# Even layer: key/value weights loaded ahead of the last two token tiles, their transposes behind the first projection tile, their scaling on POOL

### What is the reference?

```python
def rms_norm(x, gain=None):
    y = x * lax.rsqrt(jnp.mean(jnp.square(x), axis=-1, keepdims=True) + EPS)
    return y * gain if gain is not None else y

def attn_delta_mixer(h, pos, w_in, ...):
    aq, ak, av, bqkv, bz, ba, bb = _split(h @ w_in, EVEN_SPLITS)
    ...
    return jnp.concatenate([y_a, y_b], axis=-1) @ w_out

for layer in range(DEPTH):
    x = x + attn_delta_mixer(rms_norm(x, ln_mix_even[i]), ...)   # layer 0; layer 1: retention_mixer
    x = x + hierarchical_moe(rms_norm(x, ln_ffn[layer]), ...)    # 32 experts, top 2
```

### What was edited?

- SP issues the two transfers of c_kv after tile 1, the identity and the gain; tiles 2 and 3 follow behind them and ahead of c_q.
- c_kv is split in four parts of 528 columns (two k each) instead of two; the counts that others wait for are raised by two.
- PE transposes tiles 0 and 1, runs group 0, transposes tiles 2 and 3, and goes on with group 1.
- POOL, no longer DVE, scales tiles 2 and 3.
- ACT and DVE have a new order, which the rows below show.

```diff
--- before.py
+++ after.py
@@ -393,12 +393,12 @@
 
 
         WUQ = ring_r[:, 3, :]
-        E_GDN, E_OUT, E_KVQ = 6, 6 + 4 * GH, 6
+        E_GDN, E_OUT, E_KVQ = 8, 8 + 4 * GH, 8
 
         def kvq_part(i):
-            if i < 2:
-                return c_kv, WU0, slice(i * KT * 132, (i + 1) * KT * 132)
-            return c_q, WUQ, slice((i - 2) * SLOT // 4, (i - 1) * SLOT // 4)
+            if i < 4:
+                return c_kv, WU0, slice(i * KT * 66, (i + 1) * KT * 66)
+            return c_q, WUQ, slice((i - 4) * SLOT // 4, (i - 3) * SLOT // 4)
 
         def split_kvq_act(act, i):
             c, up, a = kvq_part(i)
@@ -455,9 +455,11 @@
                     if n in (0, 2):
                         pe.wait_ge(tr_out_d, KT * (n // 2) + max(k + 1, 2))
                     if n % 4 == 0 and k % 2 == 0:
-                        pe.wait_ge(sg("kvq_lower"), 1 + k // 4 if n == 0 else 3 + k // 2)
+                        pe.wait_ge(sg("kvq_lower"), (1 if n == 0 else 5) + k // 2)
                     mm = split_mm(pe, PB[n][:, 0:width], [a[:, k, t * P:(t + 1) * P] for a in (HTU0, HT_r)], [a[:, k, :] for a in w], k == 0, k == KT - 1)
                 mm.then_inc(sg("a_proj"), 1)
+                if n == 0:
+                    norm_pe(pe, 0, (2, 3))
             pe.wait_ge(sg("a_proj_out"), 4)
             pe.wait_ge(params_in, PARAMS)
             pe.wait_ge(consts_in, 16)
@@ -2643,10 +2645,8 @@
         def _(sp):
             tokens = x[0].rearrange("(t p) d -> p t d", p=P)
             sp.dma_start(X[:, 0, :], tokens[:, 0, :]).then_inc(sg("x_in0"), 16)
-            for t in range(1, NT):
-                sp.dma_start(X[:, t, :], tokens[:, t, :]).then_inc(sg(f"x_in{t}"), 16)
-                if t == 1:
-                    sp.dma_start(ident, const_even[:, 0:P]).then_inc(ident_in, 16)
+            sp.dma_start(X[:, 1, :], tokens[:, 1, :]).then_inc(sg("x_in1"), 16)
+            sp.dma_start(ident, const_even[:, 0:P]).then_inc(ident_in, 16)
             gain_load(sp, 0)
 
             def load(c):
@@ -2668,6 +2668,9 @@
             for c in range(c_moe[0]):
                 if chunks[c]:
                     load(c)
+                if c == c_kv:
+                    for t in (2, 3):
+                        sp.dma_start(X[:, t, :], tokens[:, t, :]).then_inc(sg(f"x_in{t}"), 16)
                 if c == c_q:
                     sp.dma_start(CE[:, P:], const_even[:, P:]).then_inc(consts_in, 16)
                     gain_load(sp, 1)
@@ -2708,7 +2711,12 @@
         def _(pool):
             step = Steps(pool, pool_step)
             step.then(pool.memset(mhalf[:, :], -0.5))
-            norm_pool(pool, 0, step)
+            norm_pool(pool, 0, step, (0, 1))
+            for t in (2, 3):
+                norm_pool(pool, 0, step, (t,))
+                pool.wait_ge(rstd_done, t + 1)
+                pool.wait_ge(xn_done, t)
+                pool.tensor_scalar(XN[:, t, :], X[:, t, :], rstd[:, t:t + 1], None, ALU.mult).then_inc(xn_done, 1)
             pool.wait_ge(w_landed[c_q % RING], landed(c_q))
             for dst, src in ((qk_gain[:, 0:512].rearrange("p (h d) -> p h d", h=AH), q_gain_even[0:1, None, :].to_broadcast([P, AH, ADH])),
                              (qk_gain[:, 512:640].rearrange("p (h d) -> p h d", h=AKV), k_gain_even[0:1, None, :].to_broadcast([P, AKV, ADH])),
@@ -2743,13 +2751,18 @@
         @block.scalar
         def _(act):
             step = Steps(act, act_step)
-            norm_act(act, 0)
-            norm_act_out(act, 0, 0, range(5))
+            for t in (0, 1):
+                square_act(act, 0, t)
+            norm_act_out(act, 0, 0, range(4))
             split_kvq_act(act, 0)
-            norm_act_out(act, 0, 0, range(5, KT))
+            square_act(act, 0, 2)
             split_kvq_act(act, 1)
+            norm_act_out(act, 0, 0, range(4, KT))
+            square_act(act, 0, 3)
+            for i in (2, 3):
+                split_kvq_act(act, i)
             norm_act_out(act, 0, 1)
-            for i in range(2, 6):
+            for i in range(4, 8):
                 split_kvq_act(act, i)
             attn_act(act, step)
             gdn_act(act, step)
@@ -2770,17 +2783,13 @@
         @block.vector
         def _(dve):
             step = Steps(dve, dve_step)
-            for t in range(3):
+            for t in (0, 1):
                 norm_dve(dve, t)
-            norm_dve_out(dve, 0, 0, range(2))
-            norm_dve(dve, 3)
-            norm_dve_out(dve, 0, 0, range(2, 4))
-            split_kvq_dve(dve, 0)
-            norm_dve_out(dve, 0, 0, range(4, 5))
-            split_kvq_dve(dve, 1)
-            norm_dve_out(dve, 0, 0, range(5, KT))
+            for i in range(4):
+                norm_dve_out(dve, 0, 0, (2 * i, 2 * i + 1))
+                split_kvq_dve(dve, i)
             norm_dve_out(dve, 0, 1, range(KT))
-            for i in range(2, 6):
+            for i in range(4, 8):
                 split_kvq_dve(dve, i)
             attn_dve(dve, step)
             gdn_dve(dve, step)
@@ -2796,7 +2805,7 @@
 
         @block.tensor
         def _(pe):
-            norm_pe(pe, 0)
+            norm_pe(pe, 0, (0, 1))
             attn_pe(pe)
             gdn_pe(pe)
             oute_pe(pe)
```

### Where does the old version spend its time?

How to read it: one execution, slowest core, us unless ns; L and a number is a source line. 1 busy time by engine, 2 the same in 40 slices (tenths; PEclk the granted TensorE clock), 3 DMA queues, 4 the chain that set the end, 5 groups by cost and what they waited for, 6 DMA issues and landing times.

```text
span 1690.8 us, 23369 instructions
## 1 busy us (share of the span) xinstructions
PE 1662.2 (98%) x9463; PEld 1071.0 (63%) x9463; DVE 667.3 (39%) x1202; ACT 425.7 (25%) x820; POOL 224.0 (13%) x154
## 2 busy tenths in 40 slices
PE   7999999999999999999999999999999999999998
PEld 6878888744545454546888888888854454545443
DVE  4887864532323333234414123132623332423333
ACT  4576653310111101013342322323511010111110
POOL 1600001000000000002644343442100000000000
PEclk9999999999999999999999999999999999999999
DMA  9420212699999999998222122122499999999997
GB/s 205 105 50 1 64 41 100 284 425 424 427 426 426 428 428 429 427 424 305 74 84 100 50 100 100 50 100 99 185 409 420 427 427 428 427 429 429 427 428 285
DMA packets 70157, 460.68 MB, mean 272 GB/s; under 512 B 5936, under 2 KB 31760, under 8 KB 43824
## 3 DMA queue, kind: packets, MB, share of 16 engines
q1 hardware_dynamic: 69328, 457.01, 66.2%
q0 software_dynamic: 736, 2.34, 1.2%
HBM read 457.24 MB, written 2.10 MB: 272 GB/s over the span
## 4 chain that ended last, share of the span: by engine, by line
PE 91%; DMA 3%; DVE 2%; POOL 1%; ACT 1%; issue 1%; SPq 0%; DVEq 0%; ACTq 0%; POOLq 0%
PE bank L159 30%; PE bank L1822 25%; PE bank L1840 13%; PE bank L1847 7%; PE bank L1796 7%; DMA ring<-in_w_up_dram 1%; DMA ring<-in_w_down_dram 1%; PE bank L2417 1%; PE bank L1831 1%; PE bank L1807 1%; PE bank L1515 1%; PE bank L966 1%; PE bank L953 1%; POOL ring_r L2333 1%; DMA ring<-in_w_in_even_dram 1%
## 5 line engine op out<-in xcount | busy, mean ns | idle before, releaser
L1822 PE MATMUL bank<-ring,SCR 128*64 128x512 f32 x2048 | 445.9, 592 | 2.4 <-issue 1.3
L159 PE MATMUL bank<-ring_r 128*128 128x512 f32 (+2 forms) x1120 | 338.5, 380 | 0.4 <-DVE ring_r L411 0.4
L1822 PEld LDWEIGHTS bank<-ring,SCR 128*64 128x64 f32 x2048 | 148.7, 137 | 292.0 <-issue 288.7
L159 PEld LDWEIGHTS bank<-ring_r 128*128 128x128 f32 x1120 | 206.7, 189 | 40.3 <-issue 1.8
L1840 PE MATMUL bank<-ring,SCR 128*64 128x512 f32 x1024 | 227.0, 595 | 0.2 <-DMA ring<-in_w_down_dram 0.2
L2138 DVE TENSOR_TENSOR X<-X,bank 128x512 f32<-128x512 f32 x240 | 148.3, 682 | 94.4 <-PE bank L1847 94.4
L1859 DVE SCALAR_TENSOR_TENSOR SCR<-SCR,bank 128x512 f32<-128x512 f32 x32 | 23.9, 747 | 344.1 <-PE bank L1822 344.1
L1840 PEld LDWEIGHTS bank<-ring,SCR 128*64 128x64 f32 x1024 | 70.6, 137 | 134.2 <-issue 134.1
L159 PE MATMUL bank<-ring_r,SCR_r 128*128 128x512 f32 x576 | 138.5, 395 | 0.0
L2333 POOL TENSOR_TENSOR ring_r<-ring,ring_r 128x1024 fp32r<-128x1024 f32 x48 | 117.5, 2483 | 144.1 <-ACT ring_r L2319 144.1
L1847 PE MATMUL bank<-SCR_r 128*128 128x512 f32 x512 | 132.4, 400 | 0.9 <-DVE SCR_r L1856 0.9
(11 more groups left out here) (435 smaller groups left out, 1721.8 us busy)
## 6 DMA issues: line engine op xcount, KB each, us to landing
ring<-in_w_gate_dram SPq DMA_DIRECT2D x64, 2048.0 KB, 14.1
ring<-in_w_up_dram SPq DMA_DIRECT2D x60, 2048.0 KB, 17.2
ring<-in_w_down_dram SPq DMA_DIRECT2D x60, 2048.0 KB, 14.3
ring<-in_w_in_odd_dram SPq DMA_DIRECT2D x8, 2048.0 KB, 9.5
ring<-in_w_in_even_dram SPq DMA_DIRECT2D x16, 512.0 KB, 6.8
ring<-in_w_up_dram SPq DMA_DIRECT2D x8, 1024.0 KB, 18.0
ring<-in_w_down_dram SPq DMA_DIRECT2D x8, 1024.0 KB, 16.1
ring<-in_w_out_odd_dram SPq DMA_DIRECT2D x4, 2048.0 KB, 8.4
```

Source lines behind the costliest of these rows:

```text
L159: mm = pe.matmul(out, lhs[a], rhs[b], start=(first and i == 0), stop=(last and i == 2))
L1822: mm = pe.matmul(bank[SLOTS * u:SLOTS * u + SLOTS, :], xt[:, k, SLOTS * u:SLOTS * u + SLOTS], w[u][:, k, :], start=(k == 0), stop=(k == KT ...
```

### What were the times without the change?

| | before |
|---|---|
| median of 3 runs | 1691.64 us (1691.23 to 1695.09) |
| profiled execution, span from first to last instruction | 1690.8 us |
| median less that span | 0.8 us |
| PE busy | 1662.2 us (98%) |
| DVE, ACT, POOL busy | 667.3, 425.7, 224.0 us |
| DMA | 460.68 MB, mean 272 GB/s |

### What was predicted before the run?

PE was taken as the bound: part 3 at 19.3, six matmuls 0.9, 16 transposes 2.3 put group 1 at 22.5 against 19.75, +2.7 us. On the median 1691.64 that gave 1694.3 us, range 1690.5 to 1697.5.

### Did it help?

Run time stayed within half a per cent, up by 0.17%.

| | before | after |
|---|---|---|
| median of 20 runs each | 1693.55 us (1691.23 to 1697.32) | 1696.44 us (1694.14 to 1700.77) |
| ratio to before | | 1.0017, 95% interval 1.0011 to 1.0023 |
| profiled execution | span 1690.8 us | 1695.03 us, span 1692.9 us |
| group 1 starts | 19.75 us | 22.46 us |

The change costs 0.17%, about 2.9 us (1.9 to 3.9). That is less than the 0.3% that the prediction took as the least difference worth counting, but the interval doesn't reach zero.

A forecast was written before the change was run, and what follows sets the result against it.

The forecast's parts named there:

- every later matmul keeps its distance: PE after group 1's start at 19.75: later matmuls shift equally unless something else is late; group 1 at 22.5, +2.7 us.
- The loads: Early transfers: weights complete at about 10.9, tiles 2 and 3 at about 11.6 and 12.9.
- ACT's order decides: ACT before group 0's end: squares between weight parts, no idle time, last part out at 17.0, 0.35 us later than before.
- DVE, part 3: DVE's lowering of the last weight part: ends at 18.6 to 18.9, plus 0.4 us held behind POOL's scaling.
- PE, group 0: Starts near 12.4 in four waiting pieces; last six matmuls follow part 3, 0.9 us, ending between 19.6 and 20.3.
- The transposes: The 16 for tiles 2 and 3, between groups 0 and 1: 1.8 to 3.4 us, taken as 2.3.
- I take 1.6: POOL's scaling of one tile: 0.75 to 2.38 us, taken as 1.6, hidden before the transposes of tile 3.
- The lock: DVE's part 3 can wait behind POOL's scaling of tile 3: 0 to 1.7 us, taken as 0.4.
- DVE's waits at 101, and the cap of 1.35 us on a gain: DVE waits 0.99 and 0.36 us for PE: waits grow under PE delay; at most 1.35 us of PE gain comes through.
- 1: Rival: slow POOL scaling holds part 3 and PE stays at half clock through all transposes: 1697.3 or 1698.3; chance 0.1.
- 2: Rival: the early start holds and group 1 starts before 19.75, gain cut at 1.35 us: 1690.3; chance 0.1.
- 3: Rival: nothing, within half a microsecond of 1691.6, as slack behind PE makes up for the transposes; chance 0.1.

The follow-up runs named there:

- the loads alone: The kernel before with only the transfer order changed, gain and key/value weights ahead of tiles 2 and 3: 1694.62 against 1693.46, ratio 1.0013.
- the squares late: The changed kernel with DVE scaling tiles 2 and 3 and ACT squaring them behind all four weight parts: 1694.89, ratio 1.001.
- that kernel: The changed kernel with DVE instead of POOL scaling tiles 2 and 3, squares still between weight parts: 1695.87 against 1692.89, ratio 1.0019.
- the change's second trace: The changed kernel run once more without edits: 1696.89, ratio 1.0016, group 1 at 22.73.
- PE kept busy: The changed kernel, POOL still scaling, with 34 redundant transposes added in PE's waits in group 0: 1697.22, ratio 1.0027.
- the kernel before's second trace: The kernel before run once more without edits: 1692.53, ratio 0.9997, group 1 at 19.12.
- parameters later: The kernel before with POOL's parameter loads held until the first DeltaNet chunk has landed: 1693.19 against 1693.46, ratio 1.0002.
- Group 1 first: The changed kernel with DVE scaling, squares behind all weight parts, and tiles 2 and 3 transposed after group 1: 1694.09, ratio 1.001.
- the hold: "Group 1 first" with POOL's parameter loads also held until the first DeltaNet chunk has landed: 1695.55, ratio 1.0013.
- transposes ahead: The changed kernel with DVE scaling tiles 2 and 3 and all 32 transposes ahead of group 0: 1699.25, ratio 1.0041.

### Why was the prediction right, and where not?

- **PE is the path, and every later matmul keeps its distance.** Right: 2.71 us at group 1, 2.78 at the score step, 2.9 in the medians. The table has nine more kernels of the same kind.
- **The absolute time.** 1694.3 was forecast and 1696.44 measured. Of the 2.1 us between, 1.9 are the start: the median of three runs, 1691.64, on which the sum stands, lies that much below the 1693.55 of 20 runs.
- **The loads.** Right in kind, cautious in size: the weights were to be complete at 10.9 and were at 9.34, the tiles at 11.6 and 12.9 and were at 10.63 and 11.91. It changed nothing, as said, since ACT was busy from 9.73 to 16.95 without a gap (17.0 predicted). The experiment with the loads alone shows it.
- **ACT's order decides.** Right for group 0: with the squares late it ended near 17.6 and not at 19.44. At group 1 2.2 us were gained against that kernel, a part of them by the clock.
- **DVE, part 3.** 18.56, at the lower edge of 18.6 to 18.9. The 0.4 us that I added for POOL's hold was not there: DVE's instruction began at 17.86, POOL's at 17.96.
- **PE, group 0.** It began at 12.71 (12.4 predicted) and stood still inside twice, not three times. The size was right by two errors. I had six matmuls behind part 3 (19.3 + 0.9 = 20.2). In truth parts 2 and 3 came close enough together that PE, at half speed, ran twelve from 17.30 in 2.86 us to 20.16, and never waited for part 3 at all. The step that failed is "the last six start at" part 3: at that speed six matmuls last 1.46 us, longer than the 1.40 us between the two parts.
- **The transposes.** 2.30 us (20.16 to 22.46), 2.3 predicted. As a row, from the first one's start to the last one's end, the 16 are 2.54; they took 3.50 and 1.96 in other kernels and 3.01 in the change's second trace, so the range was needed and the middle was in part luck. The half clock behind the idle stretch and the full clock within the transposes came as forecast (0.50 from 14.60 to 21.40, 1.00 from 21.50).
- **POOL.** The step that failed in size is "I take 1.6": 2.98 and 3.32. The upper end, POOL's two-input instruction at 2.38, was no upper end. The parameter loads therefore went out at 21.23 and not by 19.9. All of it was hidden, as predicted, though with 0.4 us to spare and not two. The Trainium skill (GPSIMD Engine Reference, Engine selection) has one-input work at roughly line rate; DVE's 0.75 us for the same tile against POOL's 2.98 doesn't agree, and POOL's two-input instruction of that size was the shorter one.
- **The lock.** POOL's first scaling begins 0.25 us before a weight part of DVE ends, its second 0.60 us before: 13.88 + 2.98 - 14.13 = 2.73 and 17.96 + 3.32 - 18.56 = 2.72. Counted from DVE's end both last the same, and so do the four of "PE kept busy" and the change's second trace (2.71 to 2.73). The Trainium skill (SBUF — State Buffer, Who interferes with whom) calls it an exclusive lock; by that rule it is POOL that waited here, and these four rows agree. I had looked only at DVE waiting for POOL.
- **DVE's waits at 101, and the cap of 1.35 us on a gain.** "Grown" was wrong: 0.80 for 0.99. DVE is released by PE at 84 in this trace and then keeps the same distance. The reason given for the cap, that DVE's work hangs on the first chunk, is not borne out: in the kernel before's second trace and in "parameters later", PE was 0.63 and 1.07 us sooner, all of it came through at the score step (0.66 and 1.06), and DVE's wait at the copy was 1.23 and 0.97, not shorter by as much. In the first of these the chunk landed as late as 41.31. A gain above 1.1 us did not occur, so whether any cap exists was not tried.
- **The baseline.** Not seen ahead: the landing of the weights scatters by 1.1 us between executions of the kernel before, and the trace I had is the latest of three. Against their mean the change costs 3.4 to 3.6 us in the traces, with 2.9 (1.9 to 3.9) in the medians of 20 runs. The two second traces, taken on one chip, are 22.73 - 19.12 = 3.6 us apart. The forecast of 22.5 for the start of group 1 holds against both of the change's traces (22.46 and 22.73). That the difference of 2.7 was met by 2.71 is luck: the 19.75 on its other side is the latest of three. These three come from more than one chip, so how much of the scatter is a chip's own is not known.

Of the rivals, none came: 1 needed half speed through all transposes and the slow scaling together, and the experiments show that the scaling is hidden when the transposes run at half speed and shows (0.76 us) only when they don't; 2 would have needed a group 0 that ends near 17.5, which takes ACT's other order; 3 would have needed slack behind PE, but the 2.71 us lost at group 1 were 2.78 at the score step.

What stays open is why keeping PE busy with POOL scaling is at 1.0027 (1.0016 to 1.0039) when its trace lies no later than the change's; the two intervals overlap, so it may be nothing. "Group 1 first" with and without the hold is no such case: the medians differ (+0.6 and +2.1), but the ratios are 1.0010 and 1.0013 and the traces are alike.

### What carries over to other kernels?

Work that stands in an engine's gaps is free, and loses that when its input is made late to bring something else forward; ask first which engines between the landing and the path have time to use it, since here ACT had none. In these traces a move that left the tensor engine idle for a few microseconds also cost speed behind the gap: 1.5 us of the 16 transposes. And take two or three traces of the kernel before you count on a tenth of a microsecond: here its own start scattered by 1.1 us.

### What did the runs show of the hardware?

- POOL's tensor_scalar of 128x1024 float32 took 2.98 and 3.32 us (2.72 and 2.73 from the end of DVE's instruction), longer than its two-input tensor_tensor of that size (2.38), and four times DVE's 0.75. Under it, DVE's lowerings of transposed blocks, with one input in PSUM, took 0.88 us for two (at 14.16), as they did without it.
- A 1.00 in the clock column need not mean the full clock. In "transposes ahead" eight transposes took 1.97 us, as long as at half clock in the earlier trace rows, and the stretch below reads 1.00. That trace holds no record of the clock ahead of 23.21, which is where the matmuls go from 0.22 to 0.12 us apart; the change's second trace has its first at 22.21 and shows the same. So ahead of a trace's first record the pace of the matmuls tells the clock, and the column doesn't:

```profile
14.70:16.80 2.10, 1.97 (x8) 1.57 (x8) 1.23 (x3) 2.10 (x5) 0.74 (x2) 1.00 1.09 404
```

- The first DeltaNet chunk lands late when POOL issues its parameter loads early: with the first of them issued at 18.02 or 19.32, the chunk landed at 41.15 and 41.89; with 21.03, 21.23 or 27.75, at 26.37, 26.39 and 27.46. The moment alone doesn't settle it: in "PE kept busy" they were issued at 21.11 and the chunk landed at 37.28. None of the times shows it, and the mechanism is open.
